# A head step in another order, the samples' bank moved, and the plain load issued and split at other blocks

## The edit

Six things are moved; no matmul is added or left out. (1) In a head step TensorE takes half a projection before the values, not behind them, and the other half before the weight transposes, not behind them; the turn of the next head's query ends the step. (2) The turn has a bank region of its own (`bank_q`, half of the values' bank 7) in place of the transposes' bank 6, so its waits change: it waits for `s_oe` and `s_qklo`, no longer for `s_atlo`, and the values wait for `s_qklo`. (3) The samples' projection goes to bank 5 instead of 3; their rotation and `sample_low` move from the end of a head to the first step of the next one, and the next head's first projection no longer waits for them (`z_before`). (4) VectorE rotates before it makes the low parts of the transposed weights, and these come behind `split_qkv` in the last step. (5) ScalarE takes the squares of the output before `weight_high`. (6) The second half of the normed output's transposes comes one step later, in bank 6. In the MLP the plain load is issued at block 1 of its span instead of 6, and split at blocks 19 and 25 instead of 9 and 11.

```diff
+PLAIN_LOAD_AT, PLAIN_SPLIT_AT = 1, (19, 25)
...
+        bank_q = ps[:, 7, 2 * P:4 * P]
...
-            return ps[:, 3] if t in (1, NTT) else bank_z
+            return ps[:, 3] if t == 1 else ps[:, 5] if t == NTT else bank_z
...
-            before = {0: 0, 1: 0, 2: 1, NTT: 2}.get(t, t)
+            before = {0: -1 if hp > 1 else 0, 1: 0, 2: 1, NTT: 2}.get(t, t)
             return 9 * hp + before
+
+        def out_banks(h):
+            return bank_t[1], bank_t[1 if h < HEADS - 1 else 0]
...
+            if c == PLAIN:
+                load_at[c], split_at[c] = before + PLAIN_LOAD_AT, [before + k for k in PLAIN_SPLIT_AT]
...
# TensorE
-            def qk_transposes(hp, par, t, bank=bank_t[1]):
+            def qk_transposes(hp, par, t, bank=bank_q):
...
-                    if i == 3:
+                    if i == 3 and not proj:
                         need(pe, s_one, 2 * h)
                 elif proj:
-                    pe.wait_ge(s_qklo, 8 * (h + 1) + i)
+                    if i == 4:
+                        need(pe, s_one, 2 * h)
+                    need(pe, s_atlo, 12 * h + ROUNDS[i - 1] + 2 if i > 4 else 12 * h)
...
                 need(pe, s_oe, 8 * h + i)
+                if h < HEADS - 1 or i == NTT - 1:
+                    pe.wait_ge(s_qklo, 8 * (h + 1) + i + 1 if h < HEADS - 1 else 8 * HEADS)
...
-                def turn_qk(t):
-
-                    if t == 0:
-                        need(pe, s_atlo, 12 * h)
-                    elif t >= 4:
-                        pe.wait_ge(s_atlo, 12 * h + ROUNDS[t] + 2)
-                    else:
-                        pe.wait_ge(s_qklo, 8 * (h + 1) + t)
-                    if t == 2 and normed:
-                        pe.wait_ge(s_one, 2 * h - 1)
-                    qk_transposes(h + 1, 1 - par, t)
...
-                    if 2 <= s < NTT:
+                    if proj:
+                        project(h + 1, s, 0)
+                    if s >= 2:
                         values(h, par, s - 2)
                     elif s == 0 and normed:
                         values(h - 1, 1 - par, NTT - 1)
                     if proj:
-                        project(h + 1, s, 0)
-                    if s == NTT:
-                        values(h, par, s - 2)
+                        project(h + 1, s, 1)
                     if s >= 1:
                         weight_transposes(h, s - 1, 0, proj)
                     if s >= 5:
                         weight_transposes(h, s - 1, 1, proj)
+                    if proj and s >= 1:
+                        need(pe, s_oe, 8 * h + s - 1)
+                        pe.wait_ge(s_qklo, 8 * (h + 1) + s - 1)
+                        qk_transposes(h + 1, 1 - par, s - 1)
                     if normed and s == 3:
...
-                    if proj:
-                        project(h + 1, s, 1)
-                        if s >= 1:
-                            turn_qk(s - 1)
...
# ScalarE
+                    if s == 0 and normed:
+                        sample_low(h)
...
+                    if s >= 2 and proj:
+                        o_squares(h, par, s - 2)
+                    elif s == 0 and normed and proj:
+                        o_squares(h - 1, 1 - par, NTT - 1)
                     if s >= 1:
                         weight_high(h, s - 1, 0)
                     if s >= 5:
                         weight_high(h, s - 1, 1)
...
                     if s == NTT and h < HEADS - 2:
                         split_qkv(h + 2, (0, 1))
                     if proj and s >= 1:
                         qk_high(h + 1, 1 - par, s - 1)
-                    if proj and s == NTT:
-                        sample_low(h + 1)
...
# VectorE
-                    if not proj and s == 0:
-                        rotate(h, par, NTT, k_par)
...
-                    if s >= 1:
-                        weight_low(h, s - 1, 0)
-                    if s >= 5:
-                        weight_low(h, s - 1, 1)
+                    if not proj:
+                        if s >= 1:
+                            weight_low(h, s - 1, 0)
+                        if s >= 5:
+                            weight_low(h, s - 1, 1)
...
                     if s == NTT and h < HEADS - 2:
                         split_qkv(h + 2, (0, 1))
-                    if proj and (s < NTT or h + 1 < HEADS - 1):
-                        rotate(h + 1, 1 - par, s, k_par)
-                    if proj and s >= 1:
-                        qk_low(h + 1, 1 - par, s - 1)
+                    if s == 0 and normed:
+                        rotate(h, par, NTT, k_par)
+                    if proj:
+                        if s < NTT:
+                            rotate(h + 1, 1 - par, s, k_par)
+                        if s >= 1:
+                            weight_low(h, s - 1, 0)
+                        if s >= 5:
+                            weight_low(h, s - 1, 1)
+                        if s >= 1:
+                            qk_low(h + 1, 1 - par, s - 1)
```

More of the change, by code:

```diff
@@ L975, in head @@
                         weight_transposes(h, s - 1, 1, proj)
+                    if proj and s >= 1:
+                        need(pe, s_oe, 8 * h + s - 1)
+                        pe.wait_ge(s_qklo, 8 * (h + 1) + s - 1)
+                        qk_transposes(h + 1, 1 - par, s - 1)
                     if normed and s == 3:
-                        if proj:
[L978 to L982, removed]
-                        project(h + 1, s, 1)
-                        if s >= 1:
-                            turn_qk(s - 1)
+                        pe.wait_ge(s_atlo, 12 * h)
+                        out_transposes(h - 1, 1 - par, 0, out_banks(h))
                     if s == NTT and not proj:
                         first_product(3, 6)
-                    if normed and s == 3:
-                        pe.wait_ge(s_atlo, 12 * h + ROUNDS[2] + 1)
-                        out_transposes(h - 1, 1 - par, 1, bank_t[::-1])
+                    if normed and s == (4 if proj else 3):
+                        if proj:
+                            pe.wait_ge(s_one, 2 * h - 1)
+                        else:
+                            pe.wait_ge(s_atlo, 12 * h + ROUNDS[2] + 1)
+                        out_transposes(h - 1, 1 - par, 1, out_banks(h))
             pe.wait_ge(s_ident, 16)
@@ L1342, in h_high, with qk_high @@
                                    ACT.Copy).then_inc(s_hhi, 1)
-            def qk_high(hp, par, t, bank=bank_t[1]):
+            def qk_high(hp, par, t, bank=bank_q):
                 act.wait_ge(s_qkt, 8 * hp + t + 1)
@@ L1379, in o_squares, with on_out @@
                 act.activation(junk[:], o_st[:, par, i], ACT.Square, accum_out=ssq[:, par, i:i + 1]).then_inc(s_oq, 1)
-            def on_out(h, r, banks=bank_t[::-1]):
+            def on_out(h, r, banks):
                 act.wait_ge(s_ont, 2 * h + r + 1)
@@ L1409, in head @@
                         weight_high(h, s - 1, 1)
-                    if s >= 2:
+                    if s >= 2 and not proj:
                         o_squares(h, par, s - 2)
-                    elif s == 0 and normed:
+                    elif s == 0 and normed and not proj:
                         o_squares(h - 1, 1 - par, NTT - 1)
-                    if normed and s == 3:
-                        on_out(h - 1, 0)
                     if s == NTT and h < HEADS - 2:
@@ L1419, in head @@
                         qk_high(h + 1, 1 - par, s - 1)
-                    if proj and s == NTT:
-                        sample_low(h + 1)
+                    if normed and s == 3:
+                        on_out(h - 1, 0, out_banks(h))
                     if proj and s < NTT:
                         v_high(h + 1, 1 - par, s)
-                    if normed and s == 3:
-                        on_out(h - 1, 1)
+                    if normed and s == (4 if proj else 3):
+                        on_out(h - 1, 1, out_banks(h))
             act.dma_start(g_bc[:], g_mix[0:1].to_broadcast([P, D])).then_inc(s_g, 16)
@@ L1825, in rotate, with qk_low @@
                 dve.tensor_copy(kv_st[0:n, par, t, 1], bank[0:n, 2 * P:3 * P]).then_inc(s_zfree, 1)
-            def qk_low(hp, par, t, bank=bank_t[1]):
+            def qk_low(hp, par, t, bank=bank_q):
                 dve.wait_ge(s_qkhi, 8 * hp + t + 1)
```

## The program it belongs to

```python
h = rms_norm(x, g_mix)
z = h @ w_in                                # [pool | q1,q2 | k1,k2 | v | gates], 8 heads of 2 x 64
q, k = rope(z[q part]), rope(z[k part])
# per head, prompt: causal, two softmax maps; samples: 512 cached tokens and their own
a = softmax(q1 k1') - lam * softmax(q2 k2')
o = rms_norm(a @ v, g_subln) * (1 - lam_init)
merged = gate_pool * (pool_mixer(u) @ w_pool_proj) + gate_attn * (o @ w_attn_proj)
x = x + merged @ w_o
x = x + square(relu(rms_norm(x, g_mlp) @ w_up)) @ w_down
y = rms_norm(x, g_final)
```

## The kernel as it stood

| what | value |
|---|---|
| median of 3 runs | 1711.43 us (1710.4 to 1711.77) |
| profiled execution, its time and its span | 1712.73 us, 1710.7 us |
| TensorE (PE) busy | 1667.7 us, 97% of the span, 12112 matmuls |
| VectorE (DVE) busy | 1188.4 us, 69% |
| ScalarE (ACT) busy | 736.9 us, 43% |
| GpSimd (POOL) busy | 133.7 us, 8% |
| mean granted clock of TensorE | 0.993 |
| TensorE busy, 180 to 240 us (heads) | 59.48 of 60.00 us, granted clock 1.00 |
| TensorE busy, 480 to 540 us (the last head begins) | 51.15 of 60.00 us, granted clock 0.89 |
| TensorE busy, 1500 us to the end | 197.24 of 210.7 us |

### Profiler output for the unedited kernel

How to read it: one execution, slowest core, us unless ns; L and a number is a source line. 1 busy time by engine, 2 the same in 40 slices (tenths; PEclk the granted TensorE clock), 3 DMA queues, 4 the chain that set the end, 5 groups by cost and what they waited for, 6 DMA issues and landing times.

```text
span 1710.7 us, 30509 instructions
## 1 busy us (share of the span) xinstructions
PE 1667.7 (97%) x12112; PEld 1614.6 (94%) x12112; DVE 1188.4 (69%) x1978; ACT 736.9 (43%) x1512; POOL 133.7 (8%) x244
## 2 busy tenths in 40 slices
PE   7999999999989999999999999999999999999988
PEld 7889889889878999999999999999999999999987
DVE  6677777777776788765444458777676786868686
ACT  4455555555554321265311345334433553544343
POOL 3212212222210000000000000000000000000001
PEclk9999999999999999999999999999999999999999
DMA  6202202201213527665412222444444733444223
GB/s 205 63 2 75 63 16 72 75 23 54 69 32 104 182 93 229 204 216 173 142 50 62 75 87 66 158 148 154 138 136 137 280 123 119 155 157 137 92 75 125
DMA packets 153212, 195.22 MB, mean 114 GB/s; under 512 B 7785, under 2 KB 121385, under 8 KB 151016
## 3 DMA queue, kind: packets, MB, share of 16 engines
q1 hardware_dynamic: 138352, 160.56, 29.4%
q10 hardware_dynamic: 14720, 32.72, 5.3%
HBM read 149.35 MB, written 44.13 MB: 113 GB/s over the span
## 4 chain that ended last, share of the span: by engine, by line
PE 89%; DVE 6%; issue 2%; ACT 2%; DMA 1%; POOL 0%; DVEq 0%; ACTq 0%; POOLq 0%
PE ps L1171 34%; PE ps L931 23%; PE ps L836 16%; PE ps L862 3%; PE ps L895 3%; PE ps L885 2%; PE ps L1224 1%; PE ps L1281 1%; PE ps L1078 1%; DVE kv_pages L1962 1%; DVE w_lo L1780 1%; PE ps L866 1%; DVE mx L1837 1%; PE ps L806 0%; DMA d_raw<-ff_plain_scratch 0%
## 5 line engine op out<-in xcount | busy, mean ns | idle before, releaser
L836 PE MATMUL ps<-w_hi,h_hi 128*128 128x384 f32 x520 | 182.3, 351 | 4.7 <-DVE w_lo L1780 2.7
L836 PE MATMUL ps<-w_hi,h_lo 128*128 128x384 f32 x520 | 176.8, 340 | 0.0
L836 PE MATMUL ps<-w_lo,h_hi 128*128 128x384 f32 x520 | 176.0, 338 | 0.0
L1171 PE MATMUL ps<-d_hi,m_hi 128*128 128x258 f32 x784 | 158.8, 284 | 5.3 <-DVE m_lo L2189 2.6
L1171 PE MATMUL ps<-d_lo,m_hi 128*128 128x258 f32 x784 | 159.2, 285 | 0.0
L1171 PE MATMUL ps<-d_hi,m_lo 128*128 128x258 f32 x784 | 158.2, 283 | 0.0
L1361 ACT ACTIVATE prob<-ps,nbias 128x256 f32<-128x256 f32 (+7 forms) x128 | 94.9, 742 | 84.8 <-DVE nbias L1840 82.4
L1171 PEld LDWEIGHTS ps<-d_hi,m_hi 128*128 128x128 f32 x784 | 121.6, 190 | 6.0 <-DVE x L2356 3.0
L1171 PEld LDWEIGHTS ps<-d_hi,m_lo 128*128 128x128 f32 x784 | 122.4, 190 | 0.0
L1171 PEld LDWEIGHTS ps<-d_lo,m_hi 128*128 128x128 f32 x784 | 121.8, 190 | 0.0
L1578 ACT ACTIVATE m_hi<-m_pair 128x512 fp32r<-128x512 f32 (+1 forms) x128 | 76.9, 600 | 104.3 <-PE ps L1171 91.5
(11 more groups left out here) (295 smaller groups left out, 4335.7 us busy)
## 6 DMA issues: line engine op xcount, KB each, us to landing
ff_combination_scratch<-ff_st SPq DMA_DIRECT2D x14, 1806.0 KB, 6.9
d_raw<-ff_combination_scratch ACTq DMA_DIRECT2D x21, 1032.0 KB, 7.9
w_raw<-in_w_in SPq DMA_DIRECT2D x41, 512.0 KB, 5.3
kv_pages<-in_cache_k SPq DMA_DIRECT2D x32, 512.0 KB, 5.3
kv_pages<-in_cache_v SPq DMA_DIRECT2D x32, 512.0 KB, 4.5
m_pair<-in_w_up SPq DMA_DIRECT2D x16, 1024.0 KB, 9.6
m_pair<-in_w_down SPq DMA_DIRECT2D x24, 512.0 KB, 5.4
out<-kv_st SPq DMA_DIRECT2D x16, 512.0 KB
```

Source lines behind the costliest of these rows:

```text
L836: mm = pe.matmul(bank[0:n, 0:3 * P], a[:, kt, toks(t)], w[:, :, kt, :], start=(kt == 0 and m == 0), stop=(kt == KT - 1 and m == 2))
L1171: mm = pe.matmul(acc[:, c], w[:, kt], a[:, kt % kts, c * CW:(c + 1) * CW], start=(opens and kt == 0 and m == 0), stop=(kt == n - 1 and m = ...
```

## Forecast, written ahead of the run

TensorE was taken to set the pace while the heads run. Boundary and last-step waits of 19.5 us, less 3.3 (removed waits), 3.6 (plain load) and 1.5 (last head), gave 11 us, shaded to 10: 1721 us, 1703 to 1732.

## On the chip

Run time went up by 1.7%.

| what | before | after |
|---|---|---|
| median | 1711.26 us (1709.94 to 1711.77, 5 runs) | 1740.80 us (1739.13 to 1742.01, 5 runs) |
| ratio to before, 95% interval | | 1.0172 (1.0159 to 1.0186) |
| span of the profiled execution | 1710.7 us | 1738.8 us |
| one head, from samples' projection to samples' projection (mean of six) | 62.75 us | 67.72 us |
| last head: from the samples' projection ahead of it to the gate product that waits for ScalarE's `merged` | 84.97 us | 87.02 us |

The kernel became 29.5 us slower, 1.7%. The mean of a head is taken from the starts of the first sample matmul in the trace: (525.19 - 118.90) / 6 after, (494.31 - 117.80) / 6 before. The heads alone lost 6 x 4.97 = 29.8 us.

The account below looks back on a forecast made before the run.

Parts of the forecast that it names:

- the first wait: At the change of head, TensorE stands about 1.7 us before the next head's projection, because w_lo comes later.
- The values in the last step: In the last step, where no scores run, the values need qk_lo after half a short projection: estimated 0.9 us.
- another 0.5 us there: At the boundary, the old head's last values need aT_lo, made after both halves of w_lo and qk_lo: about 0.5 us.
- The last head: Entry to the last head may give 1.5 us, since its turn no longer waits for aT_lo.
- The wait of 0.17 us for aT_lo: A query's turn waits for aT_lo at the change of head; new banks remove it, about 1.2 us over seven.
- The plain load: At the end, earlier issue and later splits return the 2.6 us wait for m_lo and about 1 us behind it.

## Afterwards

### Why the prediction was wrong: right cause at the first wait, the chain behind it not followed

The forecast was 1721 us (1703 to 1732), slower by 10 us; it came out at 1740.8, slower by 29.5.

**The main cause of the outcome.** TensorE's order was changed so that the next head's projection comes before the last values, and VectorE's order so that the weights' split, the samples' rotation, the transposed weights' low parts and the normed output stand one behind the other at the change of head. This queue, from the last weight transposes of a head to the first values of the next, became longer than TensorE's own work over the same stretch, so VectorE, 68% busy over the whole span, set the length of a head: 67.72 us in place of 62.75. Its first piece, the low part of the new weights (w_lo), comes late because ScalarE makes the high part (w_hi) behind that of the transposed weights: VectorE stood idle 2.92 us for it. The chip shows the cause by moves that leave TensorE's order as it is. Splitting the weights at the start of the last step on ScalarE and VectorE, where both had been idle, gave back 2.95 us a head (1723.5 us in all). Multiplying the normed output behind the next qk_lo, not ahead of it, gave back 1.44 (1731.8 us). Both gave back 4.40 of the 4.97 us, and the kernel stood at 1714.2 us, a ratio of 1.0013 to before; the gain of the plain load is in that, so the new order even then gains nothing. No run took back TensorE's order or the values' new wait for qk_lo by itself. The Trainium skill says under "Tensor Engine Instruction (MATMUL, LD_WEIGHTS)" of Perfetto Trace Analysis that the VectorE, ScalarE and GpSimd queues are strict FIFO; this trace agrees: aT_lo, whose input was ready at 261.44 us, ran at 263.94, right behind the w_lo ahead of it, though VectorE stood idle until 262.20.

**The first wait was right.** The forecast said that the next head's projection would stand 1.7 us for w_lo. It stood 1.64 us in each of the heads. The values in the last step, where the samples are projected, were forecast to wait 0.9 us for qk_lo; they waited 0.61.

**The step that failed: the sum ended at the first values.** The forecast took the waits one by one and stopped where the last values of the old head follow the projection, with another 0.5 us there. That wait does not show up. Up to that point 1.64 and 0.61 us were measured, 2.25 us a head where 3.1 were forecast; everything behind it was put at nothing. What shows up instead lies there: 1.30 us for the samples' rotation before the second projection, 0.81 us for qk_lo before the values of step 2, 0.29 us before the fourth projection, together 2.4 us a head or 14 us in all. They are the same lateness handed on. VectorE, late by the w_lo that it makes first, takes the samples' rotation next (moved into this step by the change), then the rotation of tile 0, which waits 1.03 us until GpSimd has read the buffers, then the normed output with 1.76 us of waiting for GpSimd's power and 1.23 us of work, and only then makes the qk_lo that the values now wait for. The rows for this were in the trace of before:

```profile
449.36 1.23 DVE L1872 TENSOR_TENSOR o_st<-o_st,o_rstd 128x1024 f32<-128x1024 f32 x1 [1.76 <-POOL o_rstd L2542]
...
451.29 0.36 PE L895 MATMUL ps<-v_hl,aT_hi 128*128 128x256 f32 x1
...
452.41 0.41 DVE L1829 TENSOR_TENSOR qk_lo<-ps,qk_hi 128x256 fp32r<-128x256 f32 x1
```

The same GpSimd wait of 1.76 us stood in the old order, and the values of step 2 ran at 451.29, 1.1 us ahead of the qk_lo that the change makes them wait for. They did not need it then, and nobody waited for it.

**A wait is not a cost.** With the wait of 1.30 us taken away alone the kernel took 1743.7 us: TensorE waited 1.83 us for qk_lo in place of 0.81. Priced as a wait it would have been worth 5 to 8 us.

**The last head.** The forecast gave it 1.5 us of gain, since its turn (the transposes of its query and key) no longer waits for aT_lo. From the samples' projection ahead of it to the gate product that waits for ScalarE's `merged` it took 87.02 us in place of 84.97. The wait of 0.17 us for aT_lo is gone, but the turn came 6.26 us behind the start of the samples' projection in place of 5.74, because the values ahead of it had waited 0.61 us for qk_lo. Then the last values of the old head wait 1.08 us for qk_lo, and the third scores 1.14 us for the samples' rotation, which now stands behind the first attention weights in VectorE's queue. So the term had the wrong sign. No run took the last head apart.

**The plain load was right.** The forecast gave it 3.6 us. The kernel before with this part alone took 1708.6 against 1710.9 us (ratio 0.9989, 0.9979 to 0.9998, which is 0.3 to 3.6 us), and from the first block of the last span to the plain blocks the trace is 3.4 us shorter.

**The sum in the trace.** 6 x 4.97 = 29.8 us in the heads, 2.05 in the last head, 1.1 ahead of the first samples' projection, and 4.9 us less from that gate product to the plain blocks, make 28.1 us, which is the difference of the spans. Of the 4.9 us the plain load has 3.4; the other 1.5 us were not followed. The 1.1 us are not of the change: the kernel before with only the plain load moved shows 1.0 of them, and the changed kernel with both moves in VectorE's queue none.

### What to carry to other kernels

When the order of work at a seam is changed, follow every engine's queue through the seam until it has caught up, not only to the first wait; an engine that is 68% busy over the span can set the pace for 18 us there. Work of one engine that nobody needs soon (here the normed output, with a round trip to a third engine) should stand behind what the pacing engine waits for next. And before a wait is priced, ask whether the instruction behind it would be held by the same queue a little later: then its removal is worth nothing.

### What the runs showed of the hardware

The granted clock fell to its lower level at some changes of head and cost nothing there. In the kernel after, TensorE ran at a granted clock of 0.50 (1.2 GHz) in two of the six changes of head, after its wait of 1.64 us for w_lo; in the one shown the half projection took 3.7 us (331.04 to 334.75), where 2.1 is usual:

```profile
330.00:332.00 2.00, 0.96 (x4) 0.99 (x5) 2.00 (x3) 2.00 (x4) 0.00 (x0) 0.82 0.00 0
332.00:334.00 2.00, 2.00 (x8) 2.00 (x7) 2.00 (x4) 0.37 (x1) 0.00 (x0) 0.50 0.00 0
334.00:336.00 2.00, 2.00 (x15) 2.00 (x14) 1.73 (x6) 0.55 (x3) 0.00 (x0) 0.83 0.00 0
```

(The columns are the window, its length, the busy time of PE, PEld, DVE, ACT and POOL, the granted clock, the DMA share and GB/s.) This head took 67.72 us as the others did, and the wait of 1.30 us behind it was missing: TensorE spent at the lower clock what it would have spent waiting. With the second projection's wait for the samples' rotation taken away the heads took 67.76 and 68.75 us by turns; the longer ones are those in which the clock fell only after the values of step 2 had waited, with no wait left behind to take it up.

The listed waits are smaller than what they cost. A head's five waits sum to 4.65 us, those of before to 0.52, but the head is 4.97 us longer. Matmuls of the projection start 0.18 us apart and are recorded 0.34 us long, so a wait that is counted from the recorded end of the last matmul misses about 0.16 us; for three more waits that is 0.5 of the missing 0.84 us, an estimate. The Trainium skill has the reason for the record in the same section of Perfetto Trace Analysis: TensorE's end times are computed, not observed.

One addition of GpSimd became short. The sum that makes the samples' rotated query (qs_st, 8x128) took 2.30 us in the kernel before at the six changes of head where VectorE's w_lo ran beside it (at one of them 440.72 to 443.03, with w_lo from 440.91 to 442.72), and 0.44 and 0.54 us in the two places without w_lo. After the change VectorE stood idle beside it, and the median was 0.45 us. The eight of them fell from 14.8 to 3.7 us together, about as much as GpSimd's busy time. That w_lo held it up fits this, but no run was made to show it.
